# Interleaving the rounded part and the rest of the stationary weights in the FFN's and the MLP's first products

### What is the reference?

```python
def swiglu(h, w_gate, w_up, w_down):
    return (jax.nn.silu(h @ w_gate) * (h @ w_up)) @ w_down
...
def squared_relu_mlp(n, w1, w2):
    return jnp.square(jax.nn.relu(n @ w1)) @ w2
...
    for l in range(DEPTH):
        ...
        h = h + squared_relu_mlp(rmsnorm(h, mlp_norm[l]), mlp_w1[l], mlp_w2[l])
```

### What was edited?

The in pieces are stored with the rounded part and the rest of each element next to each other. The buffer stays the same; a view of it with the part as the innermost index is used for writing by ScalarE and VectorE, for VectorE's reading of the rounded part, and for TensorE's weight loads. Out pieces keep their layout.

```diff
+        def parts_of(pieces, kind):
+
+            v = pieces[:, :, :]
+            if kind == "in":
+                v = v.rearrange("p s c -> p (s c)").rearrange("p (c s) -> p s c", s=2)
+            return v
+
         def ffn_piece_part(n, part, half, as_read):
-            v = w_split_ffn[steps_ffn[n][0]][n % 2][:, part, half * 1024:(half + 1) * 1024]
+            kind = steps_ffn[n][0]
+            v = parts_of(w_split_ffn[kind][n % 2], kind)[:, part, half * 1024:(half + 1) * 1024]
...
         def piece_part(number, part, half, as_read):
 
-            v = w_split[number % 2][:, part, half * 1024:(half + 1) * 1024]
+            kind = steps_mlp[(number - len(steps_ffn)) % len(steps_mlp)][0]
+            v = parts_of(w_split[number % 2], kind)[:, part, half * 1024:(half + 1) * 1024]
...
-                            w = w_split_ffn["in"][n % 2].rearrange("p s (g k n) -> p s g k n", g=2, k=KD)
+                            w = parts_of(w_split_ffn["in"][n % 2], kind).rearrange("p s (g k n) -> p s g k n", g=2, k=KD)
...
-                        w = w_split[number % 2].rearrange("p s (k n) -> p s k n", k=KD)
+                        w = parts_of(w_split[number % 2], kind).rearrange("p s (k n) -> p s k n", k=KD)
```

### What did one profiled run look like?

One profiled execution on the slowest core, in us unless ns is written; L12 is line 12 of the kernel. 1 busy time (PEld: TensorE's weight loads), 2 busy tenths in 40 slices (PEclk: granted clock), 3 DMA queues, 4 the chain that ended last, 5 costly groups with the idle time before them and its releaser, 6 DMA issues. The chain is left out here.

```text
span 2767.1 us, 38903 instructions
## 1 busy us (share of the span) xinstructions
PE 2704.7 (98%) x15424; PEld 2291.4 (83%) x15424; DVE 1978.5 (72%) x2069; ACT 1665.1 (60%) x1965; POOL 86.5 (3%) x86
## 2 busy tenths in 40 slices
PE   8999999999999999999999999999999999999998
PEld 5878999788988888888888888889768998867897
DVE  4756655586779998989899898986655555474555
ACT  3575444558467777777777777766445445354544
POOL 1000100110001000000000000011000000000000
PEclk8999999999999999999999999999999999999999
DMA  9847854865579999999999999986424544414452
GB/s 346 299 139 273 321 203 146 278 226 198 172 289 385 393 377 378 377 374 379 380 374 375 381 373 376 378 276 194 142 92 146 189 183 136 170 62 153 183 190 77
DMA packets 317754, 718.08 MB, mean 260 GB/s; under 512 B 7990, under 2 KB 26916, under 8 KB 317620
## 3 DMA queue, kind: packets, MB, share of 16 engines
q1 hardware_dynamic: 311488, 697.99, 69.5%
q0 software_dynamic: 5520, 18.02, 2.0%
q10 hardware_dynamic: 612, 0.18, 0.0%
HBM read 697.28 MB, written 18.87 MB: 259 GB/s over the span
## 5 line engine op out<-in xcount | busy, mean ns | idle before, releaser
L2775 DVE TENSOR_TENSOR ring_rest<-ring,weights_hi 128x2048 fp32r<-128x2048 f32 x270 | 607.5, 2284 | 9.7 <-ACT weights_hi L2100 7.3
L2100 ACT ACTIVATE weights_hi<-ring 128x2048 fp32r<-128x2048 f32 x270 | 516.6, 1916 | 131.9 <-PE ps L1833 75.7
L1831 PE MATMUL ps<-weights_hi,xg_hi 128*128 128x512 f32 x1008 | 400.9, 398 | 0.7 <-DVE xg_lo L2775 0.7
L1833 PE MATMUL ps<-weights_hi,xg_lo 128*128 128x512 f32 x1008 | 395.0, 392 | 0.0
L1832 PE MATMUL ps<-ring_rest,xg_hi 128*128 128x512 f32 x792 | 310.2, 392 | 0.0
L2100 ACT ACTIVATE arena<-ps 128x512 f32<-128x512 f32 (+6 forms) x307 | 157.3, 529 | 220.0 <-PE ps L1833 54.1
L1852 PE MATMUL ps<-weights_hi,hidden_split_moe 128*128 128x512 f32 x1008 | 284.1, 393 | 1.3 <-DVE hidden_split_moe L2775 1.1
L2775 DVE TENSOR_TENSOR w_split<-ring,w_split 128x1024 fp32r<-128x1024 f32 x128 | 150.9, 1221 | 154.5 <-ACT w_split L2100 154.5
L2775 DVE TENSOR_TENSOR ring_rest<-ring,mix_hi 128x2048 fp32r<-128x2048 f32 (+2 forms) x76 | 173.4, 2284 | 117.2 <-ACT mix_hi L2100 116.7
L2775 DVE TENSOR_TENSOR late_rest<-arena,weights_hi 128x2048 fp32r<-128x2048 f32 x108 | 244.5, 2286 | 5.3 <-ACT weights_hi L2100 4.3
L2100 ACT ACTIVATE weights_hi<-arena 128x2048 fp32r<-128x2048 f32 x108 | 207.0, 1917 | 62.3 <-PE ps L1833 32.5
(11 more groups left out here) (310 smaller groups left out, 5289.5 us busy)
## 6 DMA issues: line engine op xcount, KB each, us to landing
ring<-in_moe_w_gate_dram SPq DMA_DIRECT2D x54, 2048.0 KB, 10.1
ring<-in_moe_w_up_dram SPq DMA_DIRECT2D x45, 2048.0 KB, 10.1
ring<-in_moe_w_down_dram SPq DMA_DIRECT2D x36, 2048.0 KB, 9.2
ring<-in_mlp_w_dram SPq DMA_DIRECT2D x32, 2048.0 KB, 8.8
arena<-in_moe_w_down_dram SPq DMA_DIRECT2D x27, 2048.0 KB, 9.9
ring<-in_w_mod_dram SPq DMA_DIRECT2D x48, 1024.0 KB, 8.8
ring<-in_w_in_dram SPq DMA_DIRECT2D x48, 1024.0 KB, 6.2
arena<-in_moe_w_up_dram SPq DMA_DIRECT2D x18, 2048.0 KB, 10.4
```

The costliest lines, as they stand in the source:

```text
L1831: pe.matmul(b, xg_hi[:, k, :], hi[:, i, :], start=(k == 0), stop=False)
L1833: mm = pe.matmul(b, xg_lo[:, k, :], hi[:, i, :], start=False, stop=(k == KD - 1))
L2100: return act.activation(o, i, func, **kw)
L2775: return dve.tensor_tensor(o, a, b, op)
```

### How long did it take before?

| what | value |
|---|---|
| median of three executions | 2763.17 us |
| span of the profiled execution | 2767.1 us |
| TensorE matmuls (PE) busy | 2704.7 us, 98% of the span |
| weight loads (PEld) busy | 2291.4 us, 83% |
| VectorE (DVE) busy | 1978.5 us, 72% |
| ScalarE (ACT) busy | 1665.1 us, 60% |
| L2052, MLP in steps, 1536 matmuls | 182.7 us busy, 278 ns for one |
| L2061, MLP out steps, 768 matmuls | 180.5 us busy, 392 ns for one |
| weight rounding w_split, ScalarE, x128 | 128.5 us busy, 1053 ns for one |
| weight rest w_split, VectorE, x128 | 150.9 us busy, 1221 ns for one |
| granted clock, 322 to 492 us (FFN) / 2459 to 2760 us (MLP of the last layer) | 1.00 / 1.00 |

### What did the forecast say?

The prediction took TensorE as the bound where the change acts, with the same matmuls and loads in the same order. Its likeliest case added 0 + 0 for 2766 us, range 2748 to 2835.

### What happened to the run time?

Slower: a run takes 0.57% more time than it did.

| | before | after |
|---|---|---|
| median, four executions each | 2762.24 us (2759.27 to 2770.59) | 2778.30 us (2776.63 to 2779.72) |
| ratio after/before | | 1.0057, 95% interval 1.0040 to 1.0074 |
| span of the profiled execution | 2767.1 us | 2774.9 us |

The kernel got slower by 16 us, 0.57%; the interval of the ratio excludes 1. (The median before is 2762.24 us here and 2763.17 us further up because a fourth execution was added.)

What follows compares the result with a forecast made beforehand.

Steps and rivals of the forecast that it cites:

- TensorE is the bound in these steps: MLP: an in step of 48 matmuls takes 5.66 us, 118 ns each, and the out step follows without a gap.
- The writers are off the path: In steps: ScalarE and VectorE have 1.8 us to spare per piece, and their times (2.01 and 2.36 us) should hold.
- No change of the load as the likeliest case: In steps' weight loads: the 8-byte step costs nothing, 2766 us; a time within 0.5% got chance 0.52.
- 0 + 0: Whole kernel: nothing gained and nothing lost by the stepped loads, given as a time of 2766 us.
- the open point: In steps: whether stepped loads cost more; the loader has no idle time, so any extra goes into the 118 ns.
- the price list: FFN and MLP in steps: 2592 matmuls, so 1 ns of pitch is worth 2.6 us.
- The case that it set against it: In steps: loads a quarter longer, pitch 118 to about 148 ns, 77 us more, 2840 us; slower by over 0.5%: 0.34.
- Doubled loads would give 300 us more: In steps: if loads took twice as long, 300 us more, called far beyond the range.
- Reading the loader's idle time as slack: MLP: the loader idles 38 ns per load in out steps, nothing in in steps, so extra load time shows there.
- At most 3 ns to be won, from 118 to 115 ns: In steps: at the out steps' rate 256 columns take 115 ns, so at most about 9 us, 0.3%, is won.

### Why the prediction kept its range and missed the likeliest case

The main cause of the measured 16 us: in the in steps, which make the first products of the FFN and the MLP with matmuls of 256 columns, TensorE's weight loads now read every second float32. They take 194 to 198 ns instead of 188, and the matmuls behind them go every 119.9 ns instead of every 113.4. With only the loads stepped and ScalarE and VectorE writing as before, the kernel took 2776.2 us, where the kernel before, run beside it, took 2760.4 (ratio 1.0051); with only the writes stepped it took 2761.1 us (0.9996). These two kernels read other elements of the buffer than the product needs, but as many and as often. Over the 2592 matmuls 6.5 ns each are 16.9 us, and 16.1 were measured. In the one profiled execution before, a third of these matmuls (the MLP's first layer) went every 118 ns; against that execution the sum is 13.6 us.

- **TensorE is the bound in these steps: held.** The in steps and the out steps (the second products, matmuls of 512 columns) follow each other without a gap before and after, and the time came from the pitch, the time from one matmul's start to the next, not from a wait.
- **The writers are off the path: held, though not because they kept their times.** The prediction expected both writers to take as long as before. VectorE did (1223 and 1224 ns in the FFN). ScalarE went from 1047 to 1158 ns in the FFN. TensorE did not wait for it: with only the writes stepped ScalarE took 1136 ns and the kernel lost nothing (2761.1 against 2760.4 us).
- **No change of the load as the likeliest case: this is the step that failed.** The prediction put "0 + 0, a time of 2766 us" on it, and no row had shown a stepped load. A load with a step of 8 bytes does cost something here, 6.5 ns of pitch. It was named as the open point, and the price list was right: 1 ns of pitch is worth 2.6 us. The case that it set against it, a load that takes longer and shows in the pitch, is what happened. Its size was off: 30 ns assumed, 6.5 measured, so 77 us assumed and 16 measured. The 30 ns came from no row, so it is partly luck that the time fell inside the range from 2748 to 2835 us. The 2840 us of that case itself lie outside the range, and 0 + 0 on the median of 2763 us gives 2763; the 3 us up to 2766 have no term.
- **Doubled loads would give 300 us more: near what a run gave.** With a step of 16 bytes the loads took 308 to 332 ns instead of 188, less than double, but the in steps' matmuls went every 231 to 234 ns, about double, and the kernel took 3069.0 us, 308.6 more.
- **Reading the loader's idle time as slack: wrong.** The prediction took the 38 ns per load that the loader idles under 512 columns for room, and its absence under 256 columns for the reason why a longer load would show. With the step only in the MLP's loads under 512 columns, 16 bytes made a load 121 ns longer (309 ns), three times the idle time, and the pitch rose by 14 ns, not by 83. Under 256 columns the loads grew by 6 ns in the FFN and by 10 in the MLP, and the pitch rose by 6.5 in both, so it does not follow the load's duration one to one. A load's 188 ns are longer than the 113 ns from one load to the next: loads overlap each other, and idle time between them does not say how much longer one may get. Only the coarse part of the view stands: a slow load costs far more under 256 columns (118 ns with 16 bytes) than under 512 (14 ns).
- **At most 3 ns to be won, from 118 to 115 ns: wrong base.** One in step of the MLP's first layer was read. The second layer and the FFN of the same profile already went at 113.3 to 113.5 ns, below the assumed floor. And 3 ns x 2592 are 7.8 us; the prediction's 9 us need the unrounded 3.3 ns.

What remains open: whether the 6.5 ns under 256 columns are the loader's own time or a disturbance of the stream. With the 8-byte step only in the MLP's loads under 512 columns, where the loader idles, the kernel took 1.0038 of the time before (1.0024 to 1.0053) and those matmuls went every 233.3 ns instead of 229. But in the same execution matmuls of 512 columns behind loads without a step went every 233.5 ns too, in an earlier stage, so that run does not show that this difference is the work of the step. The Trainium skill (TensorE: Matmul & The Clock Gate, LDWEIGHTS) gives a load by its columns over 1.2, for 128 columns an estimate of 107 ns, which would leave little room under a pitch of 113.4. No run here measures a load without a matmul beside it.

### What carries over to other kernels?

Keep the stationary operand of TensorE without a step in float32. In this kernel 8 bytes between elements cost 6.5 ns per matmul of 256 columns; 16 bytes cost 118 ns per matmul of 256 columns and 14 ns per matmul of 512. For 8 bytes under 512 columns only the kernel's time is shown to rise, by 0.38%. If two parts must lie close together, interleave them by blocks of at least one stationary tile (blocks of 128 and 256 elements: 2759.7 us against 2760.4, no loss). Price such a change by the pitch from start to start in every stage concerned, since one stage may not be typical.

### What did the runs show that I had not expected?

- The jump between 8 and 16 bytes: 6.5 against 118 ns per matmul. The move from 4 to 8 bytes gave no hint of it.
- Two levels of the pitch with the same code: 113.4 and 117.8 ns for 256 columns, and 229 and 233.5 ns for 512. In the profiled execution of before, the MLP's first layer ran at the upper and the second at the lower level, at a granted clock of 1.00 in both (2150 to 2300 and 2600 to 2740 us); with only the writes stepped, and with the two parts interleaved by blocks, both layers ran at the lower one. The upper level of 512 columns stood in an untouched stage (744 to 768 us) of the execution with 8-byte loads in the MLP's out steps; the same stage took 229.0 ns before. Before's four executions spread over 2759.27 to 2770.59 us and the four after the change, with 119.9 ns in both layers of the profiled one, over 2776.63 to 2779.72; four each are too few to call the second spread narrower. What picks the level was not found.
- ScalarE writes with a step of 8 bytes more slowly: 1136 ns (only the writes stepped) and 1158 ns (the whole change) for 1024 elements in the FFN against 1047, where VectorE keeps its time to 2 ns.
